# Block inverses solved two at a time, and two levels of neighbouring groups side by side, in the scan of an RWKV-7 and neighbourhood-attention block

**Profile.** One profiled execution on the slowest core, in us unless ns is written; L12 is line 12 of the kernel. 1 busy time (PEld: TensorE's weight loads), 2 busy tenths in 40 slices (PEclk: granted clock), 3 DMA queues, 4 the chain that ended last, 5 costly groups with the idle time before them and its releaser, 6 DMA issues.

```text
span 969.6 us, 17426 instructions
## 1 busy us (share of the span) xinstructions
PE 832.5 (86%) x7492; PEld 651.3 (67%) x7492; DVE 492.8 (51%) x828; ACT 302.1 (31%) x628; POOL 212.3 (22%) x162
## 2 busy tenths in 40 slices
PE   2699999978764855987877989999969898899998
PEld 2387778867654424666866878888747676684497
DVE  4965988564892441244544322712994654630511
ACT  6334433333321101232333034512334432422210
POOL 0344312354442001121322000450000000002352
PEclk9799999989975977999888999999988998999999
DMA  7033251103535553221002141501221111220421
GB/s 206 23 87 101 73 152 44 44 23 110 149 96 120 147 138 70 90 89 46 3 3 94 40 130 59 109 22 44 87 66 44 44 44 44 66 88 0 129 67 66
DMA packets 117309, 74.13 MB, mean 76 GB/s; under 512 B 26864, under 2 KB 114032, under 8 KB 117232
## 3 DMA queue, kind: packets, MB, share of 16 engines
q1 hardware_dynamic: 82512, 65.38, 22.4%
q10 hardware_dynamic: 34720, 7.62, 3.9%
HBM read 65.66 MB, written 7.34 MB: 75 GB/s over the span
## 4 chain that ended last, share of the span: by engine, by line
PE 77%; DVE 11%; issue 4%; ACT 3%; DMA 3%; POOL 2%; ACTq 1%; POOLq 0%; DVEq 0%
PE bank L492 23%; PE bank L912 7%; PE bank L486 6%; PE bank L487 6%; PE bank L488 6%; PE bank L992 3%; PE bank L934 2%; PE bank L947 2%; DVE arena L1442 2%; PE bank L635 2%; PE bank L604 2%; PE bank L1023 1%; PE bank L1024 1%; PE bank L1025 1%; ACT arena L1241 1%
## 5 line engine op out<-in xcount | busy, mean ns | idle before, releaser
L492 PE MATMUL bank<-arena 128*128 128x256 f32 (+2 forms) x1024 | 239.1, 394 | 3.9 <-DVE arena L1591 3.1
L492 PEld LDWEIGHTS bank<-arena 128*128 128x128 f32 (+1 forms) x1024 | 175.7, 173 | 61.0 <-issue 16.3
L486 PE MATMUL bank<-x_hi,w_hi 128*128 128x512 f32 x192 | 82.2, 428 | 12.6 <-DVE x_lo L1448 10.5
L1830 POOL TENSOR_TENSOR w_lo<-arena,w_hi 128x1024 fp32r<-128x1024 f32 x24 | 64.3, 2688 | 83.4 <-ACT w_hi L1091 83.4
L487 PE MATMUL bank<-x_lo,w_hi 128*128 128x512 f32 x192 | 78.5, 409 | 0.0
L488 PE MATMUL bank<-x_hi,w_lo 128*128 128x512 f32 x192 | 77.8, 405 | 0.0
L1091 ACT ACTIVATE w_hi<-arena 128x1024 fp32r<-128x1024 f32 x44 | 46.0, 1055 | 73.9 <-DMA arena<-w_in 73.9
L486 PEld LDWEIGHTS bank<-x_hi,w_hi 128*128 128x128 f32 x192 | 37.9, 197 | 28.0 <-issue 12.7
L1929 POOL COPY arena<-arena 128x512 f32<-128x512 f32 x4 | 2.5, 615 | 217.2 <-DVE arena L1751 217.2
L1869 POOL TENSOR_TENSOR arena<-arena 128x512 f32<-128x512 f32 x16 | 20.2, 1261 | 131.5 <-PE bank L695 67.6
L635 PE MATMUL bank<-arena 64*64 64x32 f32 x512 | 23.1, 233 | 27.1 <-POOL arena L1869 14.9
(11 more groups left out here) (222 smaller groups left out, 1699.3 us busy)
## 6 DMA issues: line engine op xcount, KB each, us to landing
arena<-w_in SPq DMA_DIRECT2D x45, 512.0 KB, 3.9
arena<-w_ada SPq DMA_DIRECT2D x12, 1024.0 KB, 5.1
arena<-w_in SPq DMA_DIRECT2D x8, 1024.0 KB, 5.5
arena<-w_out SPq DMA_DIRECT2D x8, 1024.0 KB, 5.2
lt_dram<-arena ACTq DMA_DIRECT2D x16, 256.0 KB, 2.3
arena<-x SPq DMA_DIRECT2D x4, 512.0 KB, 7.2
arena<-x SPq DMA_DIRECT2D x1, 2048.0 KB, 7.5
out<-arena SPq DMA_DIRECT2D x8, 256.0 KB, 2.2
```

The source lines that it names most:

```text
L486: mm(o[:, :], w_hi[:, wk], x_hi, start=(k == 0), stop=False)
L492: last = mm(o, lhs(k), rhs(k), start=(k == 0), stop=(k == n - 1))
L1830: TT(WLO[n % 3][:, :], WR[n % 3][:, 0:1024], WHI[n % 3][:, :].bitcast(f32), SUB)\
```

**Timings so far.**

| | before |
|---|---|
| time, median of 3 runs | 972.33 us (971.69 to 973.28) |
| profiled execution: time, span | 971.49 us, 969.6 us |
| mean granted TensorE clock | 0.929 |
| PE busy | 832.5 us (86%) |
| DVE busy | 492.8 us (51%) |
| ACT busy | 302.1 us (31%) |
| POOL busy | 212.3 us (22%) |
| last chain: PE, DVE, issue, ACT, DMA, POOL | 77%, 11%, 4%, 3%, 3%, 2% |

**Task.**

```python
def step(S, inp):
    r_t, w_t, k_t, v_t, kk_t, a_t = inp
    sa = jnp.einsum('bhvk,bhk->bhv', S, -kk_t)
    S = (S * w_t[:, :, None, :]
         + sa[..., None] * (kk_t * a_t)[:, :, None, :]
         + v_t[..., None] * k_t[:, :, None, :])
    y_t = jnp.einsum('bhvk,bhk->bhv', S, r_t)
    return S, y_t

_, y = lax.scan(step, S0, (tm(r_h), tm(decay_h), tm(k_h), tm(v_h), tm(kk), tm(a_h)))
...
y = (y - mean) * lax.rsqrt(var + RW_GN_EPS)
...
x = x + y @ w_out
x = second_block(x, c_2, ctx_2, c_ctx_2, norm_g_2, w_ada_2, ...)
```

**Modification.** Blocks are solved in two batches of two, each with one set of VectorE operations over both (`XO`, `LTB` and `XTMP` gain an axis of 2). `first_l` and `copy_l` run one pair of products per iteration of the first stage instead of two in its later half. All inverse transfers are one store and eight fetches for each half of the heads. The first three groups belong to the first half. In the scan, level 0 of group g+1 stands beside level 1 of group g, in banks 0 and 2, with semaphores of their own; the transposed products are issued before the growth, the grams two groups ahead, `XS` has three buffers and `GM` four. The modulation moves to bank 3 and to other places in the loop.

```diff
-ORDER = [(0, 0), (1, 0), (0, 1), (1, 1)] + [(e, hb) for e in range(2, NE) for hb in range(2)]
+ORDER = [(e, hb) for hb in range(2) for e in range(3)] + [(e, hb) for e in range(3, NE) for hb in range(2)]
 GROUPS = len(ORDER)
 PLACE = {eh: g for g, eh in enumerate(ORDER)}
+DONE_BY = [max(PLACE[e, hb] for e in (2 * j, 2 * j + 1) for hb in range(2)) + 1 for j in range(NT)]
...
+        GM = [arena[:, at:at + 1024].rearrange("p (h c n) -> p h c n", h=2, c=4)
+              for at in (b0, b0 + 1024, b0 + 2048, b0 + 3072)]
+
+        XS = arena[:, ht_at:ht_at + 1536].rearrange("p (g s c n) -> p g s c n", g=3, s=2, c=4)
...
+        Z_BANKS, SA_BANK, RHS_BANK, Y_BANK, MODS_BANK = (banks[0], banks[2]), banks[1], banks[6], banks[7], 3
+        z_out = [b[:, 0:P].rearrange("p (c n) -> p c n", c=4) for b in Z_BANKS]
+        corners = [[b[:, P * w + P:P * w + 2 * P].rearrange("p (c n) -> p c n", c=4) for w in range(2)] for b in Z_BANKS]
...
+        MODS_BY = {g: {} for g in range(-1, GROUPS + 4)}
+        for n, (g, k) in enumerate([(0, 0), (0, 1), (0, 2), (1, 0), (1, 1), (1, 2), (2, 0), (2, 1), (3, 0), (3, 1), (4, 1), (5, 1),
+                                    (6, 1)]):
...
-                if c == KT - 1:
-                    bonus(c)
-                if c >= 4:
-                    first_l(2 * (c - 4))
-                    first_l(2 * (c - 4) + 1)
+                    first_l(c - 1)
+            bonus(KT - 1)
+            first_l(KT - 1)
...
             gram(0)
-            turned(0)
             pe.wait_ge(y_zeroed, 1)
-            for g in range(GROUPS + 4):
-                now, nxt, old = g < GROUPS, g + 1 < GROUPS, 0 < g <= GROUPS
+            for g in range(-1, GROUPS + 4):
+                now, nxt, old = 0 <= g < GROUPS, g + 1 < GROUPS, 0 < g <= GROUPS
                 turning = g in (8, 12, 16)
+                if nxt:
+                    off_product(g + 1, 0)
                 if now:
-                    off_product(g, 0)
+                    off_product(g, 1)
                 if old:
                     from_state(g - 1)
                 if nxt:
-                    gram(g + 1)
+                    turned(g + 1)
+                mods_here(g, 0)
+                if nxt:
+                    grow(g + 1, 0)
                 if now:
-                    grow(g, 0)
+                    grow(g, 1)
                 if old:
                     scan_sa(g - 1)
                 if now:
                     rhs_values(g)
-                mods_here(g, 0)
-                if now:
-                    off_product(g, 1)
-                if nxt:
-                    turned(g + 1)
                 mods_here(g, 1)
+                if g + 2 < GROUPS:
+                    gram(g + 2)
+                mods_here(g, 2)
                 if old:
                     scan_out(g - 1)
-                mods_here(g, 2)
-                if now:
-                    grow(g, 1)
...
-            def copy_l(q):
-
-                for i in range(4):
-                    k, (c, h) = 4 * q + i, (2 * q + i // 2, i % 2)
+            def copy_l(c):
+
+                for h in range(2):
+                    k, at = 2 * c + h, 4 * (c // 2) + 2 * h + c % 2
                     o = arrived(act, ("lt", c, h))
-                    if k >= 2:
-                        act.wait_ge(lt_out[k % 2], 16 * (k // 2))
-                    free(A(LTS[k % 2], o[:, :], ACT.Copy), ("lt", c, h))
+                    if c:
+                        act.wait_ge(lt_out[h], 16 * c)
+                    free(A(LTS[h], o[:, :], ACT.Copy), ("lt", c, h))
                     stored(act, ("lt", c, h))
-                    dst = bass.AP(lt_dram.tensor, (4 * q + i % 2 * 2 + i // 2) * NT * P * (P + 1), [[P, P], [P * (P + 1), NT], [1, P]])
-                    act.dma_start(dst, LTS[k % 2].rearrange("p (j t) -> p j t", j=NT)).then_inc(lt_out[k % 2], 16)
+                    dst = bass.AP(lt_dram.tensor, at * NT * P * (P + 1), [[P, P], [P * (P + 1), NT], [1, P]])
+                    act.dma_start(dst, LTS[h].rearrange("p (j t) -> p j t", j=NT)).then_inc(lt_out[h], 16)
 
             def fetch_blocks(q):
 
-                for i in range(2):
-                    act.wait_ge(lt_out[i], 32 * (q + 1))
-                if q:
-                    act.wait_ge(inverted, q)
+                for h in range(2):
+                    act.wait_ge(lt_out[h], 32 * (q + 1))
+                if q >= 2:
+                    act.wait_ge(inverted, q // 2)
                 src = bass.AP(lt_dram.tensor, q * UNITS * P * (P + 1), [[BLK * (P + 1), P], [P, BLK], [1, BLK]])
-                act.dma_start(LTB, src).then_inc(lt_back, 16)
-
-            def store_inverse(q):
-                act.wait_ge(inverted, q + 1)
-                dst = bass.AP(inv_dram.tensor, q * 2 * P * BLK * BLK, [[BLK * BLK, P], [P * BLK * BLK, 2], [1, BLK * BLK]])
-                act.dma_start(dst, XO.rearrange("p s a b -> p s (a b)")).then_inc(inv_out, 16)
-
-            def fetch_inverse(q):
-
-                act.wait_ge(inv_out, 16 * (q + 1))
-                for h in range(2):
+                act.dma_start(LTB[:, q % 2], src).then_inc(lt_back, 16)
+
+            def store_inverse(b):
+                act.wait_ge(inverted, b + 1)
+                dst = bass.AP(inv_dram.tensor, b * 4 * P * BLK * BLK, [[BLK * BLK, P], [P * BLK * BLK, 4], [1, BLK * BLK]])
+                act.dma_start(dst, XO.rearrange("p q s a b -> p (q s) (a b)")).then_inc(inv_out, 16)
+
+            def fetch_inverse(b):
+
+                act.wait_ge(inv_out, 16 * (b + 1))
+                for q in range(2):
                     for s in range(2):
-                        first = (2 * q + s) * P * BLK * BLK + h * 2 * T * BLK
-                        src = bass.AP(inv_dram.tensor, first, [[BLK, CH], [CH * BLK, 2 * NE], [1, BLK]])
-                        dst = XST[side[h], q // 2, s, q % 2 * 2:q % 2 * 2 + 2].rearrange("p c e n -> p (c e) n")
-                        act.dma_start(dst, src).then_inc(inv_back[q], 16)
+                        for h in range(2):
+                            first = (4 * b + 2 * q + s) * P * BLK * BLK + h * 2 * T * BLK
+                            src = bass.AP(inv_dram.tensor, first, [[BLK, CH], [CH * BLK, 2 * NE], [1, BLK]])
+                            dst = XST[side[h], b, s, q * 2:q * 2 + 2].rearrange("p c e n -> p (c e) n")
+                            act.dma_start(dst, src).then_inc(inv_back[b], 16)
...
-                if c >= 7:
-                    fetch_inverse(c - 7)
-                if c >= 6:
-                    store_inverse(c - 6)
-                if c >= 5:
-                    fetch_blocks(c - 5)
-                if c >= 4:
-                    copy_l(c - 4)
+                if c in (4, 5):
+                    fetch_blocks(c - 4)
+                if c >= 1:
+                    copy_l(c - 1)
+            copy_l(KT - 1)
             A(CST[:, 0:1], CST[:, 4:5], ACT.Copy).then_inc(act_phase, 1)
-            fetch_inverse(1)
+            store_inverse(0)
+            fetch_blocks(2)
+            fetch_blocks(3)
+            fetch_inverse(0)
...
-            copy_turned(0)
-            for g in range(GROUPS + 4):
+            for g in range(-1, GROUPS + 4):
                 nxt, old = g + 1 < GROUPS, 0 < g <= GROUPS
                 turning = g in (8, 12, 16)
-                if g == 2:
-                    fetch_inverse(3)
                 if old:
                     copy_rhs(g - 1)
-                    copy_sa(g - 1)
-                copy_mods(g, 0)
                 if nxt:
                     copy_turned(g + 1)
+                copy_mods(g, 0)
+                if old:
+                    copy_sa(g - 1)
                 copy_mods(g, 1)
+                copy_mods(g, 2)
                 if old:
                     copy_y(g - 1)
-                copy_mods(g, 2)
+                if g == 0:
+                    store_inverse(1)
                 if g == 1:
-                    fetch_inverse(2)
+                    fetch_inverse(1)
                 if turning:
                     take_y(g // 4 - 2, 0)
                     take_y(g // 4 - 2, 1)
...
-                if g < 2:
-                    store_inverse(2 + g)
-                if g == 0:
-                    fetch_blocks(3)
...
-            def solve(q, part):
-
+            def solve(b, part):
+
+                xo = XO[:, :, 0]
                 if part == 0:
-                    if q:
-                        dve.wait_ge(inv_out, 16 * q)
-                    own.own(nc.vector.memset(XO[:, 0], 0.0))
-                    own.did(nc.vector.memset(XO[:, 0].rearrange("p a b -> p (a b)")[:, 0:BLK * BLK:BLK + 1], 1.0))
-                    dve.wait_ge(lt_back, 16 * (q + 1))
+                    if b:
+                        dve.wait_ge(inv_out, 16 * b)
+                    own.own(nc.vector.memset(xo, 0.0))
+                    own.did(nc.vector.memset(xo.rearrange("p q a b -> p q (a b)")[:, :, 0:BLK * BLK:BLK + 1], 1.0))
+                    dve.wait_ge(lt_back, 32 * (b + 1))
```

(103 more changed lines are left out.)

58 lines of the change are left out of this document (28 added, 30 removed).

**Forecast.** TensorE was taken to bound most of the kernel, but not the stretch from 290 to 373 us, where it idles for chains through ScalarE, DMA and VectorE. Sum: 972 - 12 (up to the third iteration) - 3 (loop) = 957 us, range 945 to 967.

**Effect.** About level: a run takes 0.46% less time than it did.

The time falls from 972.29 us (970.87 to 976.87, 20 runs) to 968.48 us (962.92 to 973.80, 20 runs): ratio 0.9954, 95% interval 0.9937 to 0.9972. That is 4 us; 15 were forecast, and the measured time lies above the stated range.

The account below looks back on a forecast made before the run.

Parts of the forecast that it names:

- The end of the first stage: First stage's end: one pair of copies left and a cheaper joint solve bring ScalarE's phase mark 10 us earlier.
- The scan's first product: Start of the scan: the first off-diagonal product starts some 4 us earlier, as eight inverse fetches are issued behind the mark.
- The stall for the second half's inverse: Before the third group: TensorE stalls about 10 us, 14.86 before; with the 4 us, its product comes at 361, not 373.
- The loop, 3 us: Steady loop: two levels abreast remove 0.70 us idle, late gram masks return nearly as much; 0.2 us for 14 iterations.
- The way to slower: First two iterations' masks and solve stall TensorE 1 us more in each iteration, fetches take 11 us: 976 us; slower 0.06.

**Why the prediction was right in sign and wrong in size.**

The forecast was 957 us (945 to 967), with the first stage's end 10 us earlier, the scan's first product 4 us, its third iteration 12 us, and 3 us more gained in the loop. Measured: 968.48 us, 0.9954 of before (0.9937 to 0.9972), 4 us gained. Put as differences to the kernel before, stretch by stretch in us, for the forecast and two traces of the changed kernel:

| stretch | forecast | first trace | second trace |
|---|---|---|---|
| up to ScalarE's phase mark, its last instruction of the first stage | -10 | -2.9 | -7.6 |
| from there to the scan's first product | +6 | +6.7 | +8.9 |
| from there to the third iteration's first product | -8 | -7.6 | -6.9 |
| from there to the end | -3 | +5.1 | +2.5 |
| sum | -15 | +1.3 | -3.2 |

**The main cause.** The change shortens the solves and the first iterations, but it puts the store and the eight fetches of the first half's inverse, with the two block fetches of the second half between them, in one row behind the end of the first stage, 299.81 to 312.6 us, and the scan waits for the last of them. From the mark to the scan's first product it takes 14.2 and 16.4 us, 7.5 before. With that store and those eight fetches issued ahead of the mark, and nothing else altered, it takes 4.3 us, and the kernel took 955.18 us (0.9818 of before), 13 us less than the change. Of these 13 us some 6 are shown to be the row's: that trace was 1.9 to 3.3 us ahead before the moved transfers began, and net of this its first product came 4.7 to 5.8 us earlier. With the loop of before in place of the new one, where nothing was ahead, the same move brought the first product 6.0 us and the time 6.4 us forward. The rest of the 13 us came at a higher granted clock (0.90 against 0.86 and 0.88 over the scan), for a reason that stays open.

**The end of the first stage, 10 us earlier: the first step that failed.** The mark came 2.9 us earlier in one trace and 7.6 us in another (302.64 before; 299.79 and 295.02). It was to come of one pair of copies left at the end and of a cheaper joint solve. But two pairs of copies still stand there, from 290.43 us on (293.00 before), and the last still waits for a store of the pair before, which took 6.5 us to land in the first trace and 3 us in the second. The joint solve saves only 1.4 of 20.7 us of VectorE in that stage, as its large operations cost nearly twice as much. And the block products, one pair per iteration, now stand in iterations in which TensorE is busy throughout (32.0 of 32 us from 175 to 207 us, 29.7 before). With that part alone in the kernel before, GpSimd's work that waits for the bonus product came at 248.37 instead of 242.53 us, about half of that by a lower clock (0.84 against 0.97 there; a trace of the same products at 1.00 has 245.63), and the last iteration's split products, TensorE's large matmuls, began at 277.72 instead of 274.51 us. This takes back what the joint solve and its transfers save: with the whole change they begin at 274.62 us, and at 273.19 in the second trace.

**The scan's first product, 4 us earlier: failed with it.** It came 3.85 us later (313.98 against 310.13), and 1.3 us later in the second trace. That eight fetches would stand behind the mark was seen, and the 6 us that the forecast left for them was 0.7 to 2.9 us too little: the block fetches before them wait for the last stores, so that the eight start 4 to 6 us after the mark, and 6.8 us of issue and 3 us of landing follow. The larger part of the miss is the mark.

**The stall for the second half's inverse, about 10 us: right.** It was 11.55 and 11.49 us, against 14.86. From the scan's first product to the third iteration's the kernel takes 55.3 and 55.9 us instead of 62.9, near the 8 us forecast. That it comes so near is in part luck: the forecast named 5 of the 8 us, the shorter stall, which was worth 3.3; the other 3 us had no number, and 4.3 us came there, which no run splits between fewer solve operations and the new order of groups and levels. Less the late start, the third iteration begins at 369.24 or 367.34 instead of 373.00: 3.8 to 5.7 us gained instead of 12. Part of the stall is made by the new loop: its level 0 works a group ahead, and so asks for the second half one iteration earlier. With the old loop and the rest of the change TensorE did not wait for that inverse, and stood 6.11 us for ScalarE, which was issuing the fetches.

**The loop, 3 us: the second step that failed.** The wait before level 0 fell as forecast, from 7.4 to 5.0 us in all, but the wait before the growth rose from 3.9 to 5.7 us, and all waits of the loop together from 13.3 to 15.3 us (14.7 in the second trace): they moved. From the third iteration to the projections the kernel takes 165.3 and 162.7 us, 160.9 before, at a granted clock of 0.87 and 0.89 against 0.91. From the scan's first product to the last copy of its right-hand sides it took 203.4 us with the new loop and 201.7 us with the old one, both with the early fetches, so no trace shows a gain. The times of old and new loop differ by 3.4 us one way and 3.5 the other, so the loop's own worth is not settled beyond a few microseconds, nor whether the lower clock is its doing.

**The way to slower** (late gram masks costing 1 us more in each iteration, fetches of 11 us) did not come about: the waits for the masks were at most 0.6 us from the third iteration on, the fetches took 8.22 us of issue, a cost that lay within the forecast stall.

What stays open: how much the remaining stall of 11.5 us is worth alone. With the second half's fetches issued earlier the kernel took 960.9 us, 7.6 us less than the change, but the trace, of an execution of 966.69 us, shows a wait of 6.39 us for ScalarE in place of the stall.

**What to carry to other kernels.**

Work moved off a stage's tail has to go where the engine has idle time: look at the busy share of the iterations that receive it, and at what their next step waits for. When transfers are merged, follow the last chain through them (store, landing, issue, landing): the merged set starts when its last part is ready, and each issue on one engine's queue stands in the row. A pipeline that works one group further ahead also asks for its inputs one iteration earlier. And when two traces are compared, look first where they part: here one was ahead before its edit could act.

**What the runs showed of the hardware.**

A fetch of 64 KB in short runs held ScalarE's queue for 0.85 us of issue on average when eight ran alone (6.77 us), and for 1.47 us when seven ran beside weight loads of 1 MB each (10.28 us); single ones took from 0.59 to 3.09 us in one trace. From 303 to 313 us, while the eight ran alone, the 16 DMA engines were busy for 82% of the time with 78 GB/s. The stores of 256 KB landed after 2.4 us as a median of 16, and after 6.5 us at most, for the one issued at 292.16 us beside a weight load.

One program's executions differed by 11 us here (962.92 to 973.80 us, mean granted clock 0.926 and 0.918). In the loop, many small matmuls with waits between them, the mean granted clock was 0.89 in one trace and 0.91 in another, so part of it ran at the lower of the two levels, 1.2 GHz, and how much changed from one execution to the next; a difference of 4 us in one trace is then no evidence for a loop. The Trainium skill, "TensorE: Matmul & The Clock Gate", section "Part 1: The HAM clock gate", puts the default at 1.2 GHz and says activity releases it, and that the point of change varies from run to run; the two traces of one program agree (0.89 and 0.91 in the same stretch).
